# Stick-breaking attention: tail sum kept in PSUM for a group of steps, and taken in fp32r over a high and a low part

## The diff under test

L is kept as a high part (fp32r, copied by POOL) and a low part (fp32r, L minus the high part, by DVE), and the triangles are fp32r too. The tail of a group stays in one PSUM bank: at each step PE first adds the strict triangle over the previous step's L, which completes that block to a full sum, and then the inclusive triangle over the new L, each over both parts, so that a step has four fp32r products instead of two fp32 ones. R, its additions and its memsets on POOL are gone. The exponent is written over z instead of into a buffer of its own, with six z buffers. The lags of the later parts of a step grow by one, and ACT takes the exponential of step k-4 between its copy of z and the exponential for L of step k, instead of step k-3 after them.

```diff
@@ -167,8 +167,9 @@
         mems = view(RP + 48 * KB, MT, D)
         pT = view(RW + 16 * KB, 2 * XH, BANK)
 
-        consts = {n: sb(n, [P, P]) for n in ("ident", "uincl", "ustrict", "ones")}
+        consts = {n: sb(n, [P, P], dt) for n, dt in (("ident", F32), ("uincl", F32R), ("ustrict", F32R), ("ones", F32))}
         ident, uincl, ustrict, ones = (consts[n] for n in ("ident", "uincl", "ustrict", "ones"))
+        ustrict_f = ustrict[:].bitcast(F32)
         sel = sb("sel", [MH, MH, P])
         NV = 4 * KD + CW * 2 * MH + 2 * MH + MH
         vec_rows = sb("vec_rows", [NV, P])
@@ -207,13 +208,14 @@
         wold = sb("wold", [MH, NT])
 
         S0 = RW
-        NZ, NLT, NL, NX, NRB = 4, 2, 3, 4, 3
-        bufs = [view(S0 + i * BANK, BANK) for i in range(16)] + [work[:, i * BANK:(i + 1) * BANK] for i in range(4)]
+        NZ, NLT, NL = 6, 2, 4
+        L_hi = region("tail_hi", S0, NL * BANK, F32R)[:].rearrange("p (b n) -> p b n", b=NL)
+        L_lo = region("tail_lo", S0 + NL * BANK, NL * BANK, F32R)[:].rearrange("p (b n) -> p b n", b=NL)
+        Lb = [view(S0 + (NL + i) * BANK, BANK) for i in range(NL)]
+        bufs = [view(S0 + (2 * NL + i) * BANK, BANK) for i in range(16 - 2 * NL)]
+        bufs += [work[:, i * BANK:(i + 1) * BANK] for i in range(4)]
         zs, bufs = bufs[:NZ], bufs[NZ:]
         lt, bufs = bufs[:NLT], bufs[NLT:]
-        Lb, bufs = bufs[:NL], bufs[NL:]
-        ex, bufs = bufs[:NX], bufs[NX:]
-        Rb, bufs = bufs[:NRB], bufs[NRB:]
         osq, ors, of = bufs[:3]
 
         E1 = DH + 1
...
@@ -395,8 +397,7 @@
         def upto_diag(i):
             return sum(s["diag"] for s in steps[:i + 1])
 
-        def upto_R(i):
-            return sum(not s["last"] for s in steps[:i + 1])
+        group_end = [i + 1 for i, s in enumerate(steps) if s["last"]]
 
         NGRP = MH * NH2
 
...
@@ -558,32 +557,21 @@
                                 pattern=[[0, MH], [1, P]], channel_multiplier=-1).then_inc(D_masked, 1)
 
 
-            for k in range(NS + 3):
+            for k in range(NS + 4):
                 i = k - 1
                 if 0 <= i < NS:
-                    s = steps[i]
-                    lo = s["lo"]
-                    L, R, Rn = Lb[i % NL], Rb[i % NRB], Rb[(i + 1) % NRB]
+                    lo = steps[i]["lo"]
+                    L = Lb[i % NL]
                     pool.wait_ge(L_done, i + 1)
-                    if s["diag"]:
+                    if steps[i]["diag"]:
                         g.affine_select(out=L[:, lo:lo + P], in_=L[:, lo:lo + P], compare_op=ALU.is_gt,
                                         fill=0.0, base=0, pattern=[[1, P]], channel_multiplier=-1).then_inc(Lmasked, 1)
                         pool.wait_ge(Lmasked, upto_diag(i))
-                    if not s["last"]:
-                        if i >= 2:
-                            pool.wait_ge(tail_ready, i - 1)
-                        if i and upto_R(i - 1):
-                            pool.wait_ge(R_done, upto_R(i - 1))
-                        if lo:
-                            link(g.memset(Rn[:, 0:lo], 0.0))
-                        if s["first"]:
-                            g.tensor_copy(Rn[:, lo:BANK], L[:, lo:BANK]).then_inc(R_done, 1)
-                        else:
-                            g.tensor_tensor(Rn[:, lo:BANK], R[:, lo:BANK], L[:, lo:BANK], ALU.add).then_inc(R_done, 1)
-                i = k - 2
+                    g.tensor_copy(L_hi[:, i % NL, lo:BANK], L[:, lo:BANK]).then_inc(L_hi_done, 1)
+                i = k - 3
                 if 0 <= i < NS and steps[i]["diag"]:
                     lo = steps[i]["lo"]
-                    e = ex[i % NX][:, lo:lo + P]
+                    e = zs[i % NZ][:, lo:lo + P]
                     pool.wait_ge(ex_done, i + 1)
                     g.affine_select(out=e, in_=e, compare_op=ALU.is_gt, fill=NEG, base=0, pattern=[[1, P]],
                                     channel_multiplier=-1).then_inc(ex_masked, 1)
...
@@ -813,34 +801,37 @@
                           ACT.Copy).then_inc(ym_hi, 1)
 
 
-            for k in range(NS + 12):
+            for k in range(NS + 13):
                 if k < NS:
                     lo = steps[k]["lo"]
-                    z, l = zs[k % NZ], lt[k % NLT]
+                    z = zs[k % NZ]
                     act.wait_ge(z_ready, k + 1)
                     if k >= NZ:
-                        act.wait_ge(ex_done, k - NZ + 1)
+                        act.wait_ge(av_done, k - NZ + 1)
                     a(z[:, lo:BANK], psum[:, k % 2, lo:BANK], ACT.Copy).then_inc(zs_done, 1)
-                    act.wait_ge(ab_done, k + 1)
-                    link(a(l[:, lo:BANK], l[:, lo:BANK], ACT.Exp))
-                    a(l[:, lo:BANK], l[:, lo:BANK], ACT.Ln, bias=1.0).then_inc(l1_done, 1)
-                i = k - 3
+                i = k - 4
                 if 0 <= i < NS:
                     lo = steps[i]["lo"]
                     if steps[i]["diag"]:
                         act.wait_ge(ex_masked, upto_diag(i))
                     act.wait_ge(ex_done, i + 1)
-                    a(ex[i % NX][:, lo:BANK], ex[i % NX][:, lo:BANK], ACT.Exp).then_inc(a_done, 1)
-                i = k - 5
+                    a(zs[i % NZ][:, lo:BANK], zs[i % NZ][:, lo:BANK], ACT.Exp).then_inc(a_done, 1)
+                if k < NS:
+                    lo = steps[k]["lo"]
+                    l = lt[k % NLT]
+                    act.wait_ge(ab_done, k + 1)
+                    link(a(l[:, lo:BANK], l[:, lo:BANK], ACT.Exp))
+                    a(l[:, lo:BANK], l[:, lo:BANK], ACT.Ln, bias=1.0).then_inc(l1_done, 1)
+                i = k - 6
                 if 0 <= i < NS and steps[i]["last"]:
                     gi = steps[i]["g"]
                     act.wait_ge(av_done, i + 1)
                     if gi:
                         act.wait_ge(ossq_ready, gi)
                     a(osq, psum[:, 4 + gi % 2, :], ACT.Square).then_inc(osq_done, 1)
-                if k == NS + 4:
+                if k == NS + 5:
                     split_hi(PIDX["w_out", 0])
-                i = k - 7
+                i = k - 8
                 if 0 <= i < NS and steps[i]["last"]:
                     gi = steps[i]["g"]
                     act.wait_ge(ossq_ready, gi + 1)
...
@@ -1270,26 +1261,29 @@
                         dve.wait_ge(L_done, k - NLT + 1)
 
                     v.scalar_tensor_tensor(lt[k % NLT][:, lo:BANK], z, -1.0, z, ALU.mult, ALU.min).then_inc(ab_done, 1)
+                i = k - 3
+                if 0 <= i < NS:
+                    s = steps[i]
+                    lo = s["lo"]
+                    dve.wait_ge(tail_ready, i + 1)
+                    z = zs[i % NZ][:, lo:BANK]
+                    v.tensor_tensor(z, z, psum[:, 2 + s["g"] % 2, lo:BANK], ALU.subtract).then_inc(ex_done, 1)
                 i = k - 1
                 if 0 <= i < NS:
                     lo = steps[i]["lo"]
                     dve.wait_ge(l1_done, i + 1)
                     if i >= NL:
-                        dve.wait_ge(tail_ready, i - NL + 1)
-                        if upto_R(i - NL):
-                            dve.wait_ge(R_done, upto_R(i - NL))
+                        dve.wait_ge(tail_ready, i - NL + 2)
                     v.scalar_tensor_tensor(Lb[i % NL][:, lo:BANK], zs[i % NZ][:, lo:BANK], 0.0,
                                            lt[i % NLT][:, lo:BANK], ALU.max, ALU.add).then_inc(L_done, 1)
                 i = k - 2
                 if 0 <= i < NS:
                     lo = steps[i]["lo"]
-                    dve.wait_ge(tail_ready, i + 1)
-                    if i >= NX:
-                        dve.wait_ge(av_done, i - NX + 1)
-                    v.tensor_tensor(ex[i % NX][:, lo:BANK], zs[i % NZ][:, lo:BANK], psum[:, 2 + i % 2, lo:BANK],
-                                    ALU.subtract).then_inc(ex_done, 1)
-                i = k - 7
-                if k == NS + 6:
+                    dve.wait_ge(L_hi_done, i + 1)
+                    v.tensor_tensor(L_lo[:, i % NL, lo:BANK], Lb[i % NL][:, lo:BANK], L_hi[:, i % NL, lo:BANK].bitcast(F32),
+                                    ALU.subtract).then_inc(L_lo_done, 1)
+                i = k - 8
+                if k == NS + 7:
                     split_lo(PIDX["w_out", 0])
                 if 0 <= i < NS and steps[i]["last"]:
                     s = steps[i]
...
@@ -1765,21 +1759,25 @@
                     te.matmul(psum[:, k % 2, lo:BANK], skT[:, s["h"], s["j"] * P:(s["j"] + 1) * P],
                               sqT[:, s["h"], s["hf"] * BANK + lo:(s["hf"] + 1) * BANK],
                               start=True, stop=True).then_inc(z_ready, 1)
-                i = k - 2
+                i = k - 3
                 if 0 <= i < NS:
                     s = steps[i]
                     lo = s["lo"]
-                    if s["diag"]:
-                        pe.wait_ge(Lmasked, upto_diag(i))
-                    pe.wait_ge(L_done, i + 1)
-                    if i >= 2:
```

(48 more changed lines are left out.)

## What the kernel has to compute

```python
def stick_breaking(q, k, v):
    ...
    qh = q.astype(f32).transpose(0, 2, 1, 3) * (d ** -0.5)
    ...
    for blk in range(S // SB_BLOCK):
        t0 = blk * SB_BLOCK
        t1 = t0 + SB_BLOCK
        z = jnp.einsum('bhtd,bhsd->bhts', qh[:, :, t0:t1], kh[:, :, :t1])
        ...
        mask = s_idx < t_idx
        log_1m = jnp.where(mask, jax.nn.log_sigmoid(-z), 0.0)
        tail = lax.cumsum(log_1m, axis=3, reverse=True) - log_1m
        a = jnp.where(mask, jnp.exp(jax.nn.log_sigmoid(z) + tail), 0.0)
        outs.append(jnp.einsum('bhts,bhsd->bhtd', a, vh[:, :, :t1]))
    ...

def parallel_mixer(h, w_in, conv_w, conv_b, i_bias, f_bias, ml_head_g, sb_head_g, w_out):
    ...
    h_sb = stick_breaking(sq.reshape(ss), sk.reshape(ss), sv.reshape(ss))
    h_sb = head_rmsnorm(h_sb.astype(h.dtype), sb_head_g)
    y = jnp.concatenate([h_ml.reshape(B, S, ML_WIDTH), h_sb.reshape(B, S, SB_WIDTH)], axis=-1)
    return y @ w_out
```

## Where the time went without the edit

| what | value |
|---|---|
| time, median of 3 runs | 1524.75 us (1524.27 to 1526.84) |
| time of the profiled execution | 1524.39 us |
| span of that execution | 1522.4 us |
| busy share of the span: PE, DVE, ACT, POOL | 92%, 49%, 43%, 13% |
| in the stretch from 428 to 576 us, busy of 148 us: PE, DVE, ACT, POOL | 132.4, 81.3, 101.8, 63.3 us |
| granted PE clock in that stretch, as a share of full speed | 1.00 |
| first PE product of the stage, last product with the values | 423.1 us, 578.2 us |

### One profiled run, no edit

How to read it: one execution, slowest core, us unless ns; L and a number is a source line. 1 busy time by engine, 2 the same in 40 slices (tenths; PEclk the granted TensorE clock), 3 DMA queues, 4 the chain that set the end, 5 groups by cost and what they waited for, 6 DMA issues and landing times.

```text
span 1522.4 us, 20193 instructions
## 1 busy us (share of the span) xinstructions
PE 1401.9 (92%) x7773; PEld 1169.4 (77%) x7774; DVE 746.5 (49%) x811; ACT 658.0 (43%) x949; POOL 205.3 (13%) x271
## 2 busy tenths in 40 slices
PE   5999999899988888999999889898999999999991
PEld 4789998688944447999887559897788888888870
DVE  6545406612055552317402431356676666886762
ACT  6223314311166663116412430242565666775653
POOL 2000022000044440000000000000131211342220
PEclk9999999999999999999999999998999999999996
DMA  4111100111000004214211010157697777998867
GB/s 147 56 56 56 32 26 1 56 56 56 1 1 0 1 20 175 70 42 144 79 56 30 0 42 28 70 194 276 224 360 243 220 230 225 332 364 296 268 228 248
DMA packets 92955, 190.64 MB, mean 125 GB/s; under 512 B 3980, under 2 KB 38920, under 8 KB 92888
## 3 DMA queue, kind: packets, MB, share of 16 engines
q1 hardware_dynamic: 85336, 163.10, 30.1%
q0 software_dynamic: 7552, 26.60, 7.1%
HBM read 163.99 MB, written 25.69 MB: 125 GB/s over the span
## 4 chain that ended last, share of the span: by engine, by line
PE 76%; DVE 7%; DMA 5%; issue 5%; ACT 5%; POOL 1%; SPq 0%; DVEq 0%; POOLq 0%; ACTq 0%
PE psum L1597 14%; PE psum L1598 14%; PE psum L1599 14%; PE psum L1934 5%; PE psum L1936 5%; PE psum L1935 5%; DMA expert_raw_b<-in_w_e 3%; PE psum L1950 2%; PE psum L1948 2%; PE psum L1949 2%; PE psum L1848 2%; PE psum L1779 2%; PE psum L1780 1%; PE psum L1584 1%; PE psum L1918 1%
## 5 line engine op out<-in xcount | busy, mean ns | idle before, releaser
L1597 PE MATMUL psum<-w_split,act_split 128*128 128x256 f32 x896 | 256.3, 286 | 10.8 <-DVE act_split L1306 5.0
L1598 PE MATMUL psum<-w_split,act_split 128*128 128x256 f32 x896 | 255.3, 285 | 0.0
L1599 PE MATMUL psum<-w_split,act_split 128*128 128x256 f32 x896 | 255.2, 285 | 0.0
L1597 PEld LDWEIGHTS psum<-w_split,act_split 128*128 128x128 f32 x896 | 173.9, 194 | 12.8 <-DVE act_split L1306 5.9
L1598 PEld LDWEIGHTS psum<-w_split,act_split 128*128 128x128 f32 x896 | 173.9, 194 | 0.1
L1599 PEld LDWEIGHTS psum<-w_split,act_split 128*128 128x128 f32 x896 | 173.8, 194 | 0.0
L1597 PE MATMUL psum<-act_split,w_split 128*128 128x512 f32 x384 | 151.1, 394 | 9.3 <-DVE w_split L1047 9.3
L1934 PE MATMUL psum<-act_split,xT_split 128*128 128x512 f32 x384 | 152.7, 398 | 1.9 <-DVE xT_split L1507 1.9
L1598 PE MATMUL psum<-act_split,w_split 128*128 128x512 f32 x384 | 150.8, 393 | 0.0
L1599 PE MATMUL psum<-act_split,w_split 128*128 128x512 f32 x384 | 150.6, 392 | 0.0
L1936 PE MATMUL psum<-act_split,xT_split 128*128 128x512 f32 x384 | 150.3, 391 | 0.0
(11 more groups left out here) (326 smaller groups left out, 2531.1 us busy)
## 6 DMA issues: line engine op xcount, KB each, us to landing
expert_raw_b<-in_w_e SPq DMA_DIRECT2D x64, 1024.0 KB, 8.4
expert_raw_a<-in_w_e SPq DMA_DIRECT2D x32, 1024.0 KB, 6.8
arena<-in_w_in SPq DMA_DIRECT2D x14, 1024.0 KB, 5.3
arena<-in_x SPq DMA_DIRECT2D x16, 512.0 KB, 6.7
arena<-in_w_out SPq DMA_DIRECT2D x4, 1024.0 KB, 5.2
arena<-in_w_mk SPq DMA_DIRECT2D x4, 1024.0 KB, 5.1
arena<-in_w_mv SPq DMA_DIRECT2D x4, 1024.0 KB, 5.1
arena<-in_w_mq SPq DMA_DIRECT2D x4, 1024.0 KB, 5.1
```

Source lines behind the costliest of these rows:

```text
L1597: te.matmul(o, lhs(0, k), rhs(0, k), start=(k == 0), stop=False)
L1598: te.matmul(o, lhs(0, k), rhs(1, k), start=False, stop=False)
L1599: last = te.matmul(o, lhs(1, k), rhs(0, k), start=False, stop=(k == n - 1))
```

## On the chip

Faster: a run takes 0.68% less time than it did.

The changed kernel took 1515.44 us (median; 1511.32 to 1520.12) where the kernel before took 1524.94 us (1523.72 to 1529.48) beside it. The ratio is 0.9932, with a 95% interval of 0.9917 to 0.9948: it is faster by 0.7%. The new runs lie further apart than the old ones.

A forecast was written before the change was run, and what follows sets the result against it. The loop between ACT and DVE was taken as the bound. Heads of about 36.5 us instead of 38.5 give 8 to 10 us over four, less about 1 us for lag: 1515 us, range 1501 to 1526 us.

The forecast's parts named there:

- ACT waits for DVE's min, and moving an exponential into that wait gains: Stage 423 to 578 us: ACT waits 34.2 us for the min; a 0.63 us exponential there could win back most.
- The loop between ACT and DVE is the bound, and PE, though busy, is not in it: Stage 423 to 578 us: ACT's busy 101.8 us of 148 plus 34.2 us waiting for the min fill almost all.
- PE ceases to matter after the change: PE in the stage: a full step's tail falls from 1.7 to 0.9 us, about 30 us less over 48 steps.
- DVE's extra operation fits into the ring: DVE gains 0.70 us a full-width step, some 26 us in all, reaching about 107 us, as much as ACT.
- the ring: The loop between ACT and DVE: each step ACT does copy, wait for DVE's min, exp, ln, exp.
- POOL's mask makes ACT wait 0.5 to 1 us in eight steps of twelve, and that is what holds the gain down: Diagonal steps: the exponential waits 0.5 to 1 us for POOL's exponent mask, queued behind mask and copy of next L.
- POOL's cast at 0.7 us: POOL's copy of L to the high part, estimated at 0.7 us, replaces its addition of 1.27 us.
- The rival forecast: POOL's copy costs 1.27 us, masked exponent comes 0.5 us later, stage grows about 6 us to 1531 us; slower 0.12.
- About 36.5 us a head: Twelve steps of the stage take about 36.5 us instead of 38.5; four heads give 8 to 10 us.
- One more step of lag costs about 1 us: In the stage, one more step of lag takes back about 1 us of the gain.
- The gain reaches the end whole: Stages after this one keep their length, so the whole gain shows in the kernel's time.

## Looking back

### Why the prediction was right, and where its steps were not

The time was forecast as 1515 us and measured as 1515.44 us, a gain of 9.5 us. The main cause is ACT's new order: ACT takes an exponential while DVE forms the min that it used to wait for. Put into the kernel before with nothing else changed, the new order cut that wait from 8.8 to 1.7 us a head and took the kernel from 1526.7 to 1517.6 us, a ratio of 0.9938 (0.9925 to 0.9952), which cannot be told from the 0.9932 (0.9917 to 0.9948) of the whole change. The rest of the change, with ACT in its old order, gave 1521.0 us beside 1526.7 us. The two gains, 9.1 and 5.7 us, add to more than the 9.5 us of both together.

One profiled execution of each kernel shows the parts in more detail. A head (12 steps) took 38.54 us before, 36.86 us with the order alone, 36.90 us with all but the order, and 35.10 us with both, as long as PE's clock stayed at full speed. So in such a head the two halves are equal. In one of the three heads that were measured PE's clock fell after the change, and that head took 36.87 us, no better than with the order alone. Over the whole stage the order alone gave 6.0 us and the change 8.2 us.

That the size came out so well is luck: the forecast had about 2 us a head, the measured 3.44 us at full clock are more, and a fall of PE's clock and a dearer start of the stage, both unforeseen, took back about the difference.

- **ACT waits for DVE's min, and moving an exponential into that wait gains: right.** Before, ACT waited 8.8 us of a head for the min and 2.4 us for z. Moving one exponential in ACT's order, with no work changed on any engine, gave 1.68 us a head.
- **The loop between ACT and DVE is the bound, and PE, though busy, is not in it: wrong.** This was the step that missed. PE's modelled busy time was 34.5 us of a head of 38.56 us before and it waited just 4.0 us, 3.5 of them for POOL's mask of the diagonal block of L. With ACT's order alone changed it waited 2.7 us of 36.86, for that mask alone; in every other step its fp32 products ran without a wait, and ACT's wait for z rose from 2.4 to 4.0 us. So PE was next to be the bound and held the order's gain at half. With ACT in its old order, the fp32r triangles, the tail in PSUM and POOL's lighter part still gained 1.64 us a head, while DVE did one more operation; the wait for z fell from 2.4 to 0.5 us. That the shorter products gave this is likely and not shown by a run of its own. Against the other candidate, POOL's additions for R, speaks that PE nowhere waited for R, with ACT's order alone changed or before, and that in a head of either kernel POOL stood idle ahead of each of its eight masks of L until DVE had made L; the longer lag was not separated.
- **PE ceases to matter after the change: right at full clock only.** Without the products over the low part, an estimated 0.45 us of PE in a full step (two of 0.23 us), a head takes 35.26 us, no less than 35.10. Where the clock fell, a head took 1.77 us more. PE's busy time fell by 6.1 us a head (34.5 to 28.4), 24 us in four heads and not 30, and its waits rose from 4.0 to 6.5 us.
- **DVE's extra operation fits into the ring: only in part.** It was counted as work (26 us) but not as a price. With the same PE products, the subtraction of the low part (and PE's wait for it) costs 2.0 us a head (36.37 us with it, 34.35 us without), or 8.3 us of the stage; by the medians of all runs it is 13.1 us. Without any low part the whole kernel takes 1505.9 us. The 1.64 us a head that all but the order gained are what is left after this price, so before it that part gave about 3.6 us (1.64 + 2.0, an estimate, as the price was read in heads with the clock down for a while and with ACT in its new order).
- **POOL's mask makes ACT wait 0.5 to 1 us in eight steps of twelve, and that is what holds the gain down: not borne out.** ACT waited for it 2.9 us a head, in five steps. With the mask taken ahead of POOL's other work that wait was gone, and the head took 35.24 us instead of 35.10: the wait moved to the min (2.7 to 4.8 us) and to z (1.1 to 2.5 us). DVE was busy 0.8 us longer in that head and PE waited 1.1 us more for the low part, so a gain may have been eaten up there; none was measured.
- **POOL's cast at 0.7 us: too low.** It took 0.89 us at full width, because DVE's subtraction holds it up; without the subtraction it took 0.74 us. The rival forecast, a cast as dear as the addition of 1.27 us and a slower kernel, did not come.
- **About 36.5 us a head: between two values that were measured.** A head takes 35.1 us at the full PE clock and 36.9 us where the clock is down for about 8 us. The fall was not foreseen. With some added PE work it was gone in the third head, and that head took 35.22 instead of 36.87 us, so the fall cost 1.65 us there.
- **One more step of lag costs about 1 us: the start cost more.** The first normalization came 31.1 us after the stage's first product and not 29.2, so 1.9 us later, with the clock down for part of that time as well; the two were not separated.
- **The gain reaches the end whole: right.** The three heads gave 3.44, 1.69 and 3.44 us, the start cost 1.9, and the stretch behind the last normalization gave 1.5 (8.2 instead of 9.7 us): 8.2 us, the stage's 154.5 - 146.3. The stages behind it lasted 944.8 us before and after.

### What to carry to other kernels

Busy time and waits fill the period of a loop on every engine, so they do not say by themselves which engine sets the pace. Before the change ACT was busy 26.8 us of a head and waited 11.2, while PE was busy 34.5 and waited 4.0. Moving ACT's exponential into its largest wait, which costs no work at all, gave 1.68 us a head and not 8.8: the engine with the fewest waits, here PE, limits how far a gain on another can go. So look at its waits before adding up those of ACT, and run the cheap half of a change alone; here it could not be told from the whole in the kernel's time.

Before buying speed with an added operation, price it on every engine of the ring: the low part cost 8.3 us of the stage, as much as the stage had gained. A wait that can be removed by reordering is only a term if the period shrinks with it. And making PE's work shorter can cost it its clock: one such fall took 1.65 us, as much as everything but ACT's order had gained in a head.

### What the runs showed of the hardware

DVE's subtraction, an operation on two SBUF inputs, holds up POOL. Timeline of the changed kernel (start, duration):

```profile
465.67 0.42 DVE L1283 TENSOR_TENSOR tail_lo<-arena,tail_hi 128x256 fp32r<-128x256 f32 x1
...
465.82 0.42 POOL L567 TENSOR_SCALAR_AFFINE_SELECT arena<-arena 128x128 f32<-128x128 f32 x1 [1.93 <-DVE arena L1277]
...
467.80 0.55 DVE L1283 TENSOR_TENSOR tail_lo<-arena,tail_hi 128x384 fp32r<-128x384 f32 x1
...
467.95 0.55 POOL L567 TENSOR_SCALAR_AFFINE_SELECT arena<-arena 128x128 f32<-128x128 f32 x1 [0.85 <-DVE arena L1277]
```

The mask is always 128 wide, yet here it lasts as long as the subtraction that began 0.15 us ahead of it, 0.42 and 0.55 us, and ends 0.15 us behind it. Its mean over the stage was 0.47 us, and 0.29 us in the kernel without the subtraction. The Trainium skill, page "SBUF — State Buffer", section Terms, says that DVE and GpSimd arbitrate for one pair of ports, held for a full instruction, and that the loser "fully blocks". This trace agrees in that POOL's mask lasts until DVE's subtraction is over; it ends only 0.15 us later, though alone it takes 0.29 us, so part of it was done while it waited.

The granted clock of PE fell to 0.50, its lower level, in a stage where PE still was busy 122 of 146 us; ahead of the fall in the third head it had been busy 2.38 of 4 us. In the kernel with added transposes the clock stayed at 1.00 in that place, with PE busy 2.53 of 4 us in the same four. So the busy share of one such stretch does not tell the two cases apart.
